# Chunk 0's last 32 u rows in another order: eight ahead of its first v row, six beside the queries of chunk 1

### What does this kernel compute?

```python
def peer_ffn(xn, wq, sub_k1, sub_k2, u_tab, v_tab):
    ...
    def chunk(xc):                                   # 128 tokens
        qh = jnp.einsum('cd,de->ce', xc, wq).reshape(-1, PEER_HEADS, PEER_KEY_DIM)
        s1 = jnp.einsum('chd,hnd->chn', qh[..., :PEER_HALF], k1)
        s2 = jnp.einsum('chd,hnd->chn', qh[..., PEER_HALF:], k2)
        v1, i1 = lax.top_k(s1, PEER_TOPK)
        v2, i2 = lax.top_k(s2, PEER_TOPK)
        ...
        top_s, pos = lax.top_k(cand, PEER_TOPK)
        experts = jnp.take_along_axis(cidx, pos, axis=-1)
        gates = jax.nn.softmax(top_s, axis=-1)
        u_sel = u_tab[experts]
        act = jax.nn.gelu(jnp.einsum('chkd,cd->chk', u_sel, xc), approximate=False)
        w = (gates * act).astype(xc.dtype)
        v_sel = v_tab[experts]
        return jnp.einsum('chk,chkd->cd', w, v_sel)
```

### What was edited?

`AT_ONCE = 8` of the 32 u rows (e = 96 to 103) are gathered before slot 0. VectorE dots seven of them in the last seven slots of the step before, one ahead of each front slot, then forms the weights of the first six heads (these stood at the very start of the phase), then dots the eighth. The other 24 are spread anew: 18 in every second slot from 0 to 34, none in slots 36 to 59, and six in slots 60, 63, 66, 69, 72 and 75. Gelu of head 6 follows its last row, which is now in slot 14.

```diff
+    AT_ONCE = 8
     CAUGHT = ROWS - LAG
+    kept = range(EARLY + AT_ONCE, ROWS)
+    apart = len(kept) - 6
+    u_slot = {e: 2 * n if n < apart else 60 + 3 * (n - apart) for n, e in enumerate(kept)}
+    first_u = {at: e for e, at in u_slot.items()}
+    head_ends = {u_slot[(h + 1) * TOPK - 1] + 1: h for h in range(AHEAD, PH - 1)}
...
         if c != FIRST:
             return s
-        e = EARLY + s // 2
-        return e if s % 2 == 0 and e < ROWS else None
+        return first_u.get(s)
...
         if c == FIRST:
-            h = AHEAD + s // (2 * TOPK) - 1
-            return [h] if s and s % (2 * TOPK) == 0 and h < PH - 1 else []
+            return [head_ends[s]] if s in head_ends else []
...
             hold(pool, S.experts_done, c + 1, pool_passed)
+            if c == FIRST:
+                for e in range(EARLY, EARLY + AT_ONCE):
+                    gather("u", FIRST, e)
             for s in range(SLOTS):
...
                         end_first_y()
+                elif s + LEAD >= SLOTS:
+                    dot_row(FIRST, EARLY + s + LEAD - SLOTS)
                 front_slot(f, s)
-
-        for h in range(AHEAD):
-            weigh_rows(FIRST, h)
+                if c is None and s == SLOTS - 1:
+                    for h in range(AHEAD):
+                        weigh_rows(FIRST, h)
+                    for e in range(EARLY + LEAD, EARLY + AT_ONCE):
+                        dot_row(FIRST, e)
+
         over_chunks(step)
```

### What does the profiler show before the change?

How to read it: one execution, slowest core, us unless ns; L and a number is a source line. 1 busy time by engine, 2 the same in 40 slices (tenths; PEclk the granted TensorE clock), 3 DMA queues, 4 the chain that set the end, 5 groups by cost and what they waited for, 6 DMA issues and landing times.

```text
span 2910.3 us, 29785 instructions
## 1 busy us (share of the span) xinstructions
PE 2591.2 (89%) x7585; PEld 1173.6 (40%) x7585; DVE 2110.6 (73%) x5267; ACT 871.6 (30%) x2022; POOL 1986.1 (68%) x2061
## 2 busy tenths in 40 slices
PE   8999979889978899799979999799988999777777
PEld 4544434433523444244523444244523445222222
DVE  5789758866887678777887778777787757744444
ACT  3223232243213421253214521264214631211111
POOL 1026566677777777777777777777777777777775
PEclk9999999999999999999999999999999999999999
DMA  6239899899999999999999999999999999999999
GB/s 239 96 127 382 331 416 369 316 402 414 419 419 419 413 419 419 409 414 409 416 416 406 411 419 419 419 392 413 419 419 399 385 419 419 415 420 419 420 419 364
DMA packets 321344, 1125.04 MB, mean 387 GB/s; under 512 B 35937, under 2 KB 43641, under 8 KB 321176
## 3 DMA queue, kind: packets, MB, share of 16 engines
q0 software_dynamic: 294912, 1073.87, 91.7%
q1 hardware_dynamic: 26264, 49.27, 4.8%
HBM read 1114.62 MB, written 8.39 MB: 386 GB/s over the span
## 4 chain that ended last, share of the span: by engine, by line
PE 41%; DMA 25%; issue 16%; POOL 12%; DVE 4%; ACT 2%; POOLq 0%; SPq 0%; ACTq 0%; DVEq 0%
PE psum L1614 21%; DMA w_kept<-in_peer_u,experts 12%; DMA ring_v<-in_peer_v,experts 10%; PE psum L514 9%; POOL w_kept L1517 7%; POOL ring_v L1517 5%; PE psum L1038 3%; PE psum L1064 3%; PE psum L1548 2%; DVE w_kept L1933 1%; PE psum L1574 1%; DMA w_kept<-in_peer_v,experts 1%; PE psum L1564 1%; DMA qT_spill<-qT_out 1%; ACT L1751 0%
## 5 line engine op out<-in xcount | busy, mean ns | idle before, releaser
L1614 PE MATMUL psum<-ring_v,diag 128*128 128x512 f32 x3364 | 1619.6, 607 | 252.6 <-DMA ring_v<-in_peer_v,experts 163.9
L1933 DVE CUSTOM_DVE_ANT_0 w_kept<-w_kept,psum 128x1024 f32<-128x1024 f32 x928 | 1125.5, 1217 | 551.2 <-DMA w_kept<-in_peer_u,experts 548.1
L1517 POOL DMA_INDIRECT w_kept<-in_peer_u,experts x928 | 898.2, 968 | 300.1 <-issue 231.4
L1517 POOL DMA_INDIRECT ring_v<-in_peer_v,experts x878 | 847.8, 966 | 327.3 <-issue 234.5
L1614 PEld LDWEIGHTS psum<-ring_v,diag 128*128 128x128 f32 x3364 | 587.1, 191 | 1058.8 <-issue 775.2
L1760 ACT ACTIVATE diag<-ident,weights 128x128 f32<-128x128 f32 x981 | 354.2, 393 | 746.9 <-PE psum L1614 589.9
L1614 PE MATMUL psum<-w_kept,diag 128*128 128x512 f32 x560 | 269.9, 604 | 37.3 <-DMA w_kept<-in_peer_v,experts 23.5
L514 PE MATMUL psum<-w_sb,xnT 128*128 128x512 f32 x640 | 283.5, 599 | 0.8 <-ACT xnT L679 0.8
L466 POOL DMA_INDIRECT w_kept<-in_peer_u,experts x96 | 90.2, 940 | 236.7 <-DVE experts L1324 184.9
L1889 DVE SCALAR_TENSOR_TENSOR acc<-conv_in,taps,acc 128x128 f32<-128x128 f32 x720 | 205.0, 346 | 0.2
L514 PEld LDWEIGHTS psum<-w_sb,xnT 128*128 128x128 f32 x640 | 120.6, 192 | 143.4 <-issue 137.7
(11 more groups left out here) (230 smaller groups left out, 1750.9 us busy)
## 6 DMA issues: line engine op xcount, KB each, us to landing
w_kept<-in_peer_u,experts POOLq DMA_INDIRECT x1024, 9.5
ring_v<-in_peer_v,experts POOLq DMA_INDIRECT x878, 9.5
w_sb<-in_w_in SPq DMA_DIRECT2D x4, 2048.0 KB, 17.6
x_in<-in_x SPq DMA_DIRECT2D x8, 512.0 KB, 6.3
w_kept<-in_w_out SPq DMA_DIRECT2D x1, 4096.0 KB, 14.8
h_res<-in_x SPq DMA_DIRECT2D x8, 512.0 KB, 6.8
w_kept<-in_peer_wq SPq DMA_DIRECT2D x2, 2048.0 KB, 10.6
wo_sb<-in_w_out SPq DMA_DIRECT2D x1, 4096.0 KB, 19.9
```

The lines of the kernel that those rows point to most:

```text
L1517: nc.gpsimd.indirect_dma_start(slot(kind, n), None, peer_u[0] if kind == "u" else peer_v[0], bass.IndirectOffsetOnAxis(S.experts[c % 2][:, ...
L1614: last = nc.tensor.matmul(y_ps[:, j * BANK:(j + 1) * BANK], diag[:, e % DIAGS, :], slot("v", n)[:, j * BANK:(j + 1) * BANK], start=e == 0, ...
L1933: nc.vector.tensor_tensor_reduce(out=row, in0=row, in1=hn, scale=1.0, scalar=0.0, op0=ALU.mult, op1=ALU.add, accum_out=dots[:, e:e + 1]).t ...
```

### How fast was the old version?

| | |
|---|---|
| time, median of 3 | 2911.9 us (2911.26 to 2916.59) |
| the profiled execution's span | 2910.3 us |
| PE, DVE, POOL, ACT busy | 89%, 73%, 68%, 30% of the span |
| bytes moved by DMA | 1125.04 MB, mean 387 GB/s |
| of these in gathers | 1073.87 MB in 2048 rows, 0.524 MB each |
| chain that ended last | PE 41%, DMA 25%, issue 16%, POOL 12%, DVE 4% |

### What did the forecast say?

Gathers bound it up to chunk 1's mix, TensorE through mix and queries, then VectorE's search. Minus 8.8 plus 5.0 us leaves about 3.8 gained, another 1.2 makes about 5: 2907 us, range 2900 to 2913.

### What happened to the run time?

Run time stayed within half a per cent, up by 0.21%.

The changed kernel took 2919.16 us (median of 7 runs, 2915.02 to 2923.5) beside 2911.26 us of the kernel before (2908.97 to 2916.59 in 7 runs). The medians lie 7.9 us apart; the ratio is 1.0021, 95% interval 1.0012 to 1.003, which is 3.5 to 8.7 us slower. The forecast was 5 us faster.

A forecast was written before the change was run, and what follows sets the result against it.

The forecast's parts named there:

- what bounds the stretch: Around chunk 1's mix: gathers bound the kernel up to the mix, TensorE through mix and queries, then VectorE's search.
- the six rows count for little: Beside the queries: six moved rows fill idle DMA time, but TensorE sets the pace, so they count for little.
- the term that failed first: Before the first v row: about seven more of the eight early rows moved in idle DMA time, minus 8.8 us.
- the second term: Slots 0 to 42: 26 u rows, counting the eight, where they held 22, plus 5.0 us.
- the third term: Between residual and norm: VectorE has one dot fewer, another 1.2 us gained.
- The strongest way to the other side: First heads' weights wait behind seven dots; first v rows and chunk 1's attention slip some 8 us: 2915 us; slower 0.08.

### Why was the prediction wrong?

**The main cause.** The forecast was 2907 us, 5 us less than before; the kernel took 2919.16. The eight u rows put ahead of chunk 0's first v row (each a gather of 0.524 MB) are work for a DMA that is full from 356 us until just before chunk 1's mix (its product with w_out, which starts at 449.5 us before), and only three of them find idle time. Put ahead alone, without the six rows beside the queries, they made the kernel as slow as the whole change did (ratio 1.002 to the kernel before, against 1.0021); with the six alone the ratio was 1.0001. With three ahead in place of eight the ratio was 1.0003. With all eight ahead and fewer rows behind them (every third slot in place of every second) it was 1.0001. So it is neither the place of the eight nor their dots that costs, but the sum of rows asked for ahead of the mix.

**Right: what bounds the stretch, and that the six rows count for little.** The forecast said that gathers bound the kernel up to the mix, TensorE through the mix and the queries, and that only the stretch before the mix counts. In the queries the DMA went from 216 to 313 GB/s, in the mix from 421 to 284, and the distance from the start of the mix to VectorE's search stayed 63.6 us (449.47 to 513.03 before, 453.07 to 516.70 after). In a second trace of the changed kernel it was 65.3 us: just before the queries one v row took TensorE 3.56 us there in place of 1.88, at a granted clock of 0.50 (the lower of its two levels, 1.2 GHz) from 491 to 493 us. TensorE had stood idle for 2.3 us shortly before it, in the first trace too, where the clock stayed at 1.00.

**Wrong, the term that failed first: the idle DMA time that the eight rows fill.** The forecast took GpSimd's stop of 14.6 us and a DMA share of 0.64 between 340 and 360 us for room for seven rows, 8.8 us. It held three, 3.8 us (212 to 292 GB/s over 20 us is 1.6 MB; a row is 0.524 MB). The windows show why. Their columns are the engines' busy us, PEclk, DMA share and GB/s; the kernel before:

```profile
344.00:348.00 4.00, 4.00 (x10) 1.71 (x9) 2.02 (x7) 2.10 (x3) 0.00 (x0) 1.00 0.10 39
348.00:352.00 4.00, 4.00 (x14) 1.94 (x13) 1.28 (x2) 0.60 (x1) 0.00 (x0) 1.00 0.29 72
352.00:356.00 4.00, 3.03 (x16) 1.69 (x14) 0.08 (x1) 3.37 (x7) 0.84 (x1) 1.00 0.91 221
```

The changed kernel:

```profile
344.00:348.00 4.00, 4.00 (x11) 1.75 (x10) 2.02 (x7) 2.10 (x3) 0.14 (x1) 1.00 0.97 384
348.00:352.00 4.00, 4.00 (x14) 2.02 (x13) 4.00 (x7) 0.60 (x1) 0.91 (x1) 1.00 0.52 116
352.00:356.00 4.00, 2.95 (x15) 1.57 (x13) 2.85 (x6) 3.51 (x9) 2.85 (x4) 1.00 0.85 209
```

Only the first of the three windows is filled. Six rows fill the u ring; the seventh waited 6.95 us for a buffer, because VectorE's first dot stands behind the first phase's last normalisation and ran at 349.06 us. The rows issued from 351 us on are moved when the weights of the mix and the queries (two loads of 4 MB, issued at 350.2 and 354.0 us and landed 20.8 and 39.7 us later) and the spill of attention's q (issued at 353.7 us, 19.3 us) are under way, that is, in full time: from 356 to 376 us both traces move 409 GB/s and more in every 4 us.

**Wrong, the second term: what the fuller start costs at the mix.** For the u rows beside the v rows of the first slots the forecast counted four u rows more up to slot 42 (26 for 22), 5.0 us. But at slot 35 (of the 128 that chunk 0's rows go by), before the thinned slots begin, there are eight more (26 for 18). Eight less three are five rows, 6.3 us at 1.25 us a row, and TensorE was 6.1 us late at the convolution's transposes there. The four rows that slots 36 to 42 no longer ask for should have given back 5.0 us and gave 2.5. From those transposes to the mix the kernel before took 12.1 us, waiting for v rows; the changed kernel took 9.7 us, and so did the one with every third slot (9.8 us). In the changed kernel the chain goes through the convolution's normalisation there and no longer through a v row's DMA. The sum that the traces give is minus 3.8 us for the idle time and plus 7.5 us (ten less 2.5): plus 3.7 us, and the mix started 3.6 us late. The 2.5 is itself read from these traces, so that this agreement proves little. In the second trace it was 4.7 us at the mix, 5.4 us at chunk 1's experts and 6.5 us at the end.

The count of rows is borne out at slot 35, where it can be set against traces that it was not made from. Two things have to be taken off there: how late the execution's first of the 32 gathers was, and a v row just before the transposes, which TensorE ran at a granted clock of 0.50 in some traces. Here it is in the second trace of the changed kernel, and behind it in the kernel before:

```profile
439.10 3.61 PE L1621 MATMUL psum<-ring_v,diag 128*128 128x512 f32 x4 [2.82 <-DMA ring_v<-in_peer_v,experts]
```

```profile
433.61 1.96 PE L1614 MATMUL psum<-ring_v,diag 128*128 128x512 f32 x4 [2.79 <-DMA ring_v<-in_peer_v,experts]
```

| kernel | rows more than before by slot 35, less the three in idle time | by the count | measured lateness | first gather late | slow v row | left |
|---|---|---|---|---|---|---|
| changed, second trace | 5 | 6.3 us | 7.1 us | -0.2 us | 1.65 us | 5.7 us |
| changed, gelu of head 6 put back to slot 32 | 5 | 6.3 us | 7.0 us | -0.4 us | 1.5 us | 6.0 us |
| eight ahead alone | 5 | 6.3 us | 9.6 us | 1.4 us | 1.6 us | 6.6 us |
| eight ahead, every third slot | -1 | -1.3 us | 1.5 us | 1.1 us | 1.7 us | -1.3 us |
| three ahead | 0 | 0 us | 0.4 us | 0.1 us | 0 us | 0.3 us |

TensorE had waited 2.8 us for that row in the kernel before too, at a clock of 1.00; why the clock fell in some traces only is not shown. It is not the main cause: the kernel with every third slot had such a row too and lost nothing. At the mix the count holds for the eight ahead alone (6.3 us; of the 9.0 measured 6.0 are left when the late start and the slow row are taken off), but not for the change, where it gives 1.3 us for 3.6: that is the part of the second term that thinning the rows did not give back.

**Wrong, the third term: VectorE's lighter residual.** The forecast let VectorE do one dot fewer between chunk 1's residual (L1142) and its norm (L1158), worth 1.2 us. From the one to the other it took 6.09 us before (477.14 to 483.23) and 6.09 us after (480.81 to 486.90): nothing was won. There is one dot between them in both kernels, and both have it in slot 60: after the change it is that of the first of the six late rows (483.32 us). With the eight rows ahead alone, where the last u row stands in slot 46, no dot is left there, and it took 4.97 us (486.10 to 491.07). The price was about right (1.1 us), but the change left a dot in that place. With three rows in the first term the forecast's sum of minus 5 us becomes nothing, with 7.5 us in the second it becomes plus 2.5, and without this third one plus 3.7.

**The strongest way to the other side was partly the right one.** The forecast's main rival had the weights of the first heads wait behind seven dots whose rows land among the weight loads, and with them the first v rows and chunk 1's attention slip, to 2915 us. The slip came (TensorE's first v row at 372.9 for 365.4 us), but not through the weights of the first heads. VectorE did form them 6.6 us later (362.55 for 355.92 us), yet the diagonals for the first v rows, which ScalarE makes from them, were as early as before, because in both kernels they stand behind its work for attention. First before, then after:

```profile
364.94 0.68 ACT L1760 ACTIVATE diag<-ident,weights 128x128 f32<-128x128 f32 x2
```

```profile
364.81 0.68 ACT L1767 ACTIVATE diag<-ident,weights 128x128 f32<-128x128 f32 x2
```

The row itself was late: issued at 357.3 us behind five u rows that were still on their way, it took 15.4 us to land, where before, with no u row on its way, it took 7.7 us. The Trainium skill's page "DMA: Bandwidth & Descriptors", section "Queues, rings and completion order", says that each DMA engine goes round between the queues that have work, packet by packet, and, in its paragraph on the queues of SyncE and ScalarE, that on each engine descriptors are taken in ring order. If GpSimd's queue keeps to this as well, a v row gets its turn only behind the u rows ahead of it, and shares the engines with the weight loads besides. The trace agrees: the five u rows and the v row landed in the order of their issue (at 360.3, 362.9, 365.6, 368.2, 370.8 and 372.75 us), mostly 2.6 us apart, where a row alone is 1.25 us of a full DMA. No run here took the weight loads away. Nor was the late first row what cost in the end: with the 18 rows behind the eight in every third slot it was as late (372.8 us) and the mix started at 448.7 us.

**What stays open.** In the second trace of the changed kernel about 1 us more is lost after chunk 1's experts (5.4 to 6.5 us), in the first 0.7 us was won back (3.3 to 2.6 us). The medians lie 7.9 us apart, more than either trace shows. No run separates this from the spread of executions, which was over 7 us among eleven of one kernel.

### What carries over to other kernels?

Where DMA is full up to a point, count the bytes asked for up to that point and take off only the idle time that a transfer can really reach: an issuing engine's stop of 14.6 us held three rows here, because the ring ran out of buffers after six, and three of those places were in use before the change already. Work taken out of a stage that another engine paces (here the mix) frees nothing, and work put into such a stage's idle DMA is free only in the sense that it doesn't cost; the gain must come from the stage that it left. Before moving loads ahead, list what has to land soon behind them in the same queue.

### What was not expected of the hardware?

The table loads of ScalarE were hidden in two kernels (three rows ahead; eight ahead with every third slot): four more of 1.28 us each between 340 us and the mix (13 for 9) left the mix within 0.8 us of the kernel before. The landing time of one and the same 0.524 MB gather, the first v row, was 7.7 us before and 15.4 us in the changed kernel, where five u rows were still on their way ahead of it; the median of GpSimd's gathers over the whole kernel before is 9.5 us. A dip of TensorE's granted clock to 0.50 cost 1.6 to 1.7 us for one v row (3.61 for 1.96 us, and 3.56 for 1.88 us), and made most of the difference between the two traces of the changed kernel up to the search.
